# Routing tile by tile beside the output projection, and a first expert that looks up its tokens alone

## What was changed

The second norm works by halves of a tile, and each tile's transposes, router product (router weights stationary, result turned back), choice of four, gates and values stand between the next tiles' w_out products. The tables move to other SBUF addresses. Expert 0 first looks up its tokens only (`tok_done`), then the gates; the overflow list is computed between expert 0's gate/up tiles, and `routed` follows it. GpSimd's program is unchanged but for the count of `h2_norm`.

```diff
             if c < RAW:
-                sp.wait_ge(wo_done, TT)
+                sp.wait_ge(wo_done, 2 * TT)
...
+        std(TT)
         for t in range(TT - 1):
-            std(TT + t)
...
+            h2_turned_out(t)
+            std(TT + t + 1)
+            logits_out(t)
+            if t < TT - 2:
+                gate_exp(t)
+        h2_turned_out(TT - 1)
+        gate_exp(TT - 2)
+        logits_out(TT - 1)
+        tile_hi(0, 1, 0, 0)
+        gate_exp(TT - 1)
+        for c in range(1, XSPL):
             tile_hi(c, 1, c, c)
...
+        def choose(t):
+            dve.wait_ge(lg_turned, t + 1)
+            seq.link(v.tensor_tensor(logits[:, t, :], psX[:, 1, t * E:(t + 1) * E], b_rt[:], ALU.add))
+            seq.link(v.max(top_v[:, t, :], logits[:, t, :]))
+            seq.mark(v.max_index(top_i[:, t, :], top_v[:, t, :], logits[:, t, :]))
+            v.tensor_scalar(gate_e[:, t, :], top_v[:, t, 0:TOPK], top_v[:, t, 0:1], None,
+                            ALU.subtract).then_inc(ge_in, 1)
...
+        def place(t):
+            dve.wait_ge(pos_done, max(t + 1, TT - 1))
+            seq.link(v.tensor_tensor(posm[:, t, 0:E], posb[:, t, :], psA[:, t // (TT - 1), t * E:(t + 1) * E], ALU.add))
+            return v.tensor_scalar(slots[:, t, :], iota[:, 0:P], posm[:, t, 0:1], None, ALU.is_equal)
...
+        mix_norm(0)
+        mix_norm(1)
+        choose(0)
+        seq.mark(weigh(0))
+        mix_norm(2)
+        choose(1)
+        seq.mark(weigh(1))
+        mix_norm(3)
+        choose(2)
+        seq.mark(place(0))
+        seq.mark(place(1))
+        seq.join()
+        place(2).then_inc(early_slots, 1)
+        choose(3)
+        seq.join()
+        place(3).then_inc(slot_ready, 1)
+        dve.wait_ge(tok_done, 1)
+        v.tensor_scalar(gidx[:], psD[:, 0, 0:1], BIG, None, ALU.add).then_inc(tab_ready, 1)
+        seq.mark(weigh(2))
+        weigh(3).then_inc(vals_ready, 1)
...
+        tile_lo(0, 0, 0)
+        turned_lo(xT_hi_s, 1, xT_hi, xT_lo, xT_lo_s)
+        tile_lo(1, 1, 1)
...
+        take_table(0, seq)
...
+        tile_lo(4, 4, 4)
+        dve.wait_ge(pre_done, 1)
...
+        tile_lo(5, 5, 5)
+        tile_lo(0, 6, 6)
+        dve.wait_ge(ovlist_done, 1)
+        v.tensor_copy(ovtab[:], psX[0:1, 1, 260:260 + 2 * OVMAX + 1]).then_inc(routed, 1)
+        tile_lo(1, 7, 7)
         shift_queue(seq)
         take_table(2, seq)
...
+                if j == 0 and t >= 2:
+                    turn_logits(t - 2)
+                if j == 2 and t >= 1:
+                    turn_h2(t - 1)
+            if t >= 1:
+                route(t - 1)
+        turn_h2(TT - 1)
+        turn_logits(TT - 2)
+        pe.wait_ge(wo_evac, 2 * (TT - 1))
+        positions(0)
+        positions(1)
+        route(TT - 1)
+        positions(2)
+        turn_logits(TT - 1)
+        positions(3)
...
         turn_x(0)
+        pe.wait_ge(vals_ready, 1)
+        table(0, 0)
         split_ready(xT_hi_s, xT_lo_s, 1)
-        pe.wait_ge(routed, 1)
         for c in range(GUC):
             gate_up(c, c)
             if c == 0:
+                overflow_counts()
+            if c == 1:
                 table(1, 1)
+            if c == 3:
+                overflow_ranks()
+            if c == 5:
+                overflow_list()
             if c == GUC - 2:
                 pe.wait_ge(tab_ready, 2)
                 table(2, 2)
...
+        pe.wait_ge(routed, 1)
         body(1)
```

More of the change, by code:

```diff
@@ L165, in build @@
     h2T = at("h2T", 128, [P, KT, T])
[L166 to L183, removed]
+    posm = at("posm", 188, [P, TT, E + 2])
+    vals = at("vals", 189, [P, TT, E + 2, 4], F32R)
+    gval = at("gval", 168, [P, TT, E])
+    dval = at("dval", 168.5, [P, TT, E])
+    posb = at("posb", 169, [P, TT, E])
+    member3 = at("member3", 169.5, [P, TT, 3 * E])
+    ovflag = at("ovflag", 171, [3 * E, 1])
+    ovpre = at("ovpre", 171.125, [3 * E, 1])
+    ovhot = at("ovhot", 171.25, [3 * E, OVMAX])
+    top_v = at("top_v", 171.5, [P, TT, 8])
+    top_i = at("top_i", 171.625, [P, TT, 8], U32)
+    top_f = at("top_f", 171.75, [P, TT, 8])
+    gate_e = at("gate_e", 171.875, [P, TT, TOPK])
+    hot = at("hot", 176, [P, 2, 3, E, TOPK])
+    logitsT = at("logitsT", 179, [E, P])
+    logits = at("logits", 179.5, [P, TT, E])
+    gate_s = at("gate_s", 187, [P, TT])
+    gate_r = at("gate_r", 187.125, [P, TT])
+    gates = at("gates", 187.25, [P, TT, TOPK])
     ovtab = at("ovtab", 108, [1, 2 * OVMAX + 1], I32)
@@ L296, in build @@
     h2_norm, h2_turned, h2T_evac, h2_out = S("h2_norm"), S("h2_turned"), S("h2T_evac"), S("h2_out")
-    lg_done, ge_in, ge_exp = S("lg_done"), S("ge_in"), S("ge_exp")
+    lg_done, lg_out, lg_turned = S("lg_done"), S("lg_out"), S("lg_turned")
+    ge_in, ge_exp = S("ge_in"), S("ge_exp")
+    counts_in, early_slots, tok_done, vals_ready = S("counts_in"), S("early_slots"), S("tok_done"), S("vals_ready")
+    counts_done = S("counts_done")
     mem_ready, pos_done, flag_ready, pre_done, ovhot_ready, ovlist_done, routed = (
@@ L518, in _ @@
         for t in range(TT):
-            pool.wait_ge(h2_norm, t + 1)
+            pool.wait_ge(h2_norm, 2 * (t + 1))
             g.dma_start(h2_tiles[t], h2[:, t, :]).then_inc(h2_out, 16)
@@ L768, in tile_hi @@
                 if n == 0:
-                    act.wait_ge(wo_done, TT)
+                    act.wait_ge(wo_done, 2 * TT)
             else:
@@ L775, in step_hi, with h2_turned_out, logits_out, gate_exp @@
             tile_hi(tile_slot(c), tile_uses(i, c), tile_no(i, c), c)
-        for t in range(TT - 1):
-            std(TT + t)
[L780 to L788, removed]
+        def h2_turned_out(t):
+            for half in range(2):
+                act.wait_ge(h2_turned, 2 * t + half + 1)
+                ps = psX[:, 2 + half, :].rearrange("p (k c) -> p k c", k=4)
+                s_.copy(h2T[:, 4 * half:4 * half + 4, t * P:(t + 1) * P], ps).then_inc(h2T_evac, 1)
+        def logits_out(t):
+            act.wait_ge(lg_done, t + 1)
+            if t >= 1:
+                act.wait_ge(lg_turned, t)
+            s_.copy(logitsT[:], psX[0:E, 0, 0:P]).then_inc(lg_out, 1)
+        def gate_exp(t):
+            act.wait_ge(ge_in, t + 1)
+            s_.activation(gate_e[:, t, :], gate_e[:, t, :], ACT.Exp).then_inc(ge_exp, 1)
+        std(TT)
+        for t in range(TT - 1):
+            h2_turned_out(t)
[9 more added lines that the diff above has]
+        for c in range(1, XSPL):
             tile_hi(c, 1, c, c)
@@ L1012, in _ @@
         dve.wait_ge(lnmix_in, 32)
[L1013 to L1017, removed]
-                                       ALU.add).then_inc(wo_evac, 1)
[L1019 to L1022, removed]
+        seq.mark(v.memset(vals[:].bitcast(F32), 0.0))
@@ new lines, in _, with mix_norm @@
+        seq.mark(v.memset(posm[:], -1.0))
+        def mix_norm(t):
+            for half in range(2):
+                cols = slice(512 * half, 512 * (half + 1))
+                dve.wait_ge(wo_done, 2 * t + half + 1)
+                v.scalar_tensor_tensor(h2[:, t, cols], h2[:, t, cols], ALPHA, psA[:, 2 * (t % 2) + half, :], ALU.mult,
+                                       ALU.add).then_inc(wo_evac, 1)
+                dve.wait_ge(wo_evac, 2 * t + half + 1)
+                seq.mark(v.bn_stats(stats[:, t, 6 * half:6 * half + 6], h2[:, t, cols]))
+            seq.join()
+            v.bn_aggr(mv[:, t, :], stats[:, t, :]).then_inc(var_ready, 1)
+            dve.wait_ge(std_ready, TT + t + 1)
+            seq.link(v.reciprocal(rstd[:, t:t + 1], rstd[:, t:t + 1]))
+            for half in range(2):
+                cols = slice(512 * half, 512 * (half + 1))
+                row = h2[:, t, cols]
+                seq.link(v.scalar_tensor_tensor(row, row, mv[:, t, 0:1], lnmix_g[:, cols], ALU.subtract, ALU.mult))
+                v.scalar_tensor_tensor(row, row, rstd[:, t:t + 1], lnmix_b[:, cols], ALU.mult,
+                                       ALU.add).then_inc(h2_norm, 1)
@@ new lines, in _ @@
+        shape = [P, E, TOPK]
+        def choose(t):
[6 more added lines that the diff above has]
+            seq.join()
+            seq.link(v.tensor_copy(top_f[:, t, :], top_i[:, t, :]))
+            seq.link(v.tensor_tensor(hot[:, t % 2, 0], iota[:, 0:E].unsqueeze(2).broadcast_to(shape),
+                                     top_f[:, t, 0:TOPK].unsqueeze(1).broadcast_to(shape), ALU.is_equal))
+            v.tensor_reduce(member3[:, t, 0:E], hot[:, t % 2, 0], AX_X, ALU.add).then_inc(mem_ready, 1)
+            dve.wait_ge(mem_ready, t + 1)
+            seq.mark(v.tensor_scalar(vals[:, t, 0:E, 0], member3[:, t, 0:E], tokcode[:, t:t + 1], None, ALU.mult))
+            seq.mark(v.tensor_scalar(posb[:, t, :], member3[:, t, 0:E], BIG, -BIG, ALU.mult, ALU.add))
@@ new lines, in weigh @@
+        def weigh(t):
+            dve.wait_ge(ge_exp, t + 1)
+            seq.mark(v.tensor_tensor(hot[:, t % 2, 1], hot[:, t % 2, 0],
```

(143 more changed lines are left out.)

## The program it belongs to

```python
h = layer_norm(DEEPNORM_ALPHA * h + mixed @ w_out[l], ln_mix_g[l], ln_mix_b[l])
ffn = moe_ffn(h, w_router[l], ...)       # 512 tokens, 1024 wide
...
logits = (xt @ w_router + b_router).astype(jnp.float32)      # 32 experts
top_val, top_idx = lax.top_k(logits, TOP_K)                  # TOP_K = 4
gates = jax.nn.softmax(top_val, axis=-1)
...
# each expert, on the tokens that chose it:
gu = xb @ w_gate_up[e] + b_gate_up[e]
gate = jnp.minimum(gu[:, :D_FF], SWIGLU_LIMIT)
up = jnp.clip(gu[:, D_FF:], -SWIGLU_LIMIT, SWIGLU_LIMIT)
glu = gate * jax.nn.sigmoid(SWIGLU_ALPHA * gate)
return ((up + 1.0) * glu) @ w_down[e] + b_down[e]
```

## Where the time went without the edit

| | before |
|---|---|
| median of 3 runs | 1929.81 us (1926.93 to 1930.73) |
| the profiled execution | 1928.25 us |
| its span | 1926.6 us |
| TensorE busy (PE) | 1830.2 us, 95% |
| VectorE busy (DVE) | 1387.5 us, 72% |
| ScalarE busy (ACT) | 1081.2 us, 56% |
| GpSimd busy (POOL) | 274.9 us, 14% |
| chain that ended last | PE 91%, DVE 5%, DMA 1%, issue 1%, ACT 1% |

### Its profile

One profiled execution on the slowest core, in us unless ns is written; L12 is line 12 of the kernel. 1 busy time (PEld: TensorE's weight loads), 2 busy tenths in 40 slices (PEclk: granted clock), 3 DMA queues, 4 the chain that ended last, 5 costly groups with the idle time before them and its releaser, 6 DMA issues.

```text
span 1926.6 us, 25983 instructions
## 1 busy us (share of the span) xinstructions
PE 1830.2 (95%) x9168; PEld 1505.0 (78%) x9169; DVE 1387.5 (72%) x1373; ACT 1081.2 (56%) x857; POOL 274.9 (14%) x253
## 2 busy tenths in 40 slices
PE   4999999999999868999999999999999999999984
PEld 4997897778888856888888888888888888888862
DVE  6224523332434467999999999999999999999965
ACT  2423323454412145777777777777777777777750
POOL 2000000000000011212212212212212212212200
PEclk9999999999999878999999999999999999999997
DMA  8322122212231367999999999999999999999945
GB/s 263 96 88 66 56 76 66 66 44 88 88 108 68 136 244 268 342 366 370 353 368 370 351 368 369 350 374 368 353 375 366 356 373 373 344 378 366 351 160 223
DMA packets 139842, 490.59 MB, mean 255 GB/s; under 512 B 20097, under 2 KB 65537, under 8 KB 106514
## 3 DMA queue, kind: packets, MB, share of 16 engines
q1 hardware_dynamic: 119168, 461.40, 64.4%
q0 software_dynamic: 16336, 26.78, 3.9%
q10 hardware_dynamic: 4290, 1.73, 0.4%
HBM read 483.29 MB, written 23.86 MB: 263 GB/s over the span
## 4 chain that ended last, share of the span: by engine, by line
PE 91%; DVE 5%; DMA 1%; issue 1%; ACT 1%; ACTq 0%; DVEq 0%; POOLq 0%
PE psA L1240 21%; PE psA L1242 20%; PE psA L1241 20%; PE psX L1240 6%; PE psX L1241 6%; PE psX L1242 6%; PE psX L1247 4%; DVE wlo L1028 1%; PE psX L1393 1%; PE psX L1379 1%; PE psX L1352 1%; PE psX L1510 1%; PE psA L1445 1%; PE psA L1491 1%; PE psX L1462 1%
## 5 line engine op out<-in xcount | busy, mean ns | idle before, releaser
L1028 DVE TENSOR_TENSOR wlo<-raw,whi 128x2048 fp32r<-128x2048 f32 x384 | 859.7, 2284 | 36.8 <-ACT whi L772 36.7
L772 ACT CAST whi<-raw 128x2048 fp32r<-128x2048 f32 x384 | 727.6, 1911 | 231.7 <-PE psA L1242 218.3
L1240 PE MATMUL psA<-whi,xT_hi 128*128 128x512 f32 x1024 | 407.0, 397 | 2.4 <-issue 2.4
L1242 PE MATMUL psA<-whi,xT_lo 128*128 128x512 f32 x1024 | 400.4, 391 | 0.0
L1241 PE MATMUL psA<-wlo,xT_hi 128*128 128x512 f32 x1024 | 400.3, 391 | 0.0
L1240 PEld LDWEIGHTS psA<-whi,xT_hi 128*128 128x128 f32 x1024 | 193.5, 189 | 41.3 <-issue 2.8
L1242 PEld LDWEIGHTS psA<-whi,xT_lo 128*128 128x128 f32 x1024 | 193.0, 189 | 41.6
L1241 PEld LDWEIGHTS psA<-wlo,xT_hi 128*128 128x128 f32 x1024 | 193.6, 189 | 38.4
L1240 PE MATMUL psX<-whi,aT_hi 128*128 128x512 f32 x512 | 202.7, 396 | 5.8 <-DVE aT_lo L1121 5.8
L1242 PE MATMUL psX<-whi,aT_lo 128*128 128x512 f32 x512 | 200.0, 391 | 0.0
L1241 PE MATMUL psX<-wlo,aT_hi 128*128 128x512 f32 x512 | 200.0, 391 | 0.0
(11 more groups left out here) (288 smaller groups left out, 2394.2 us busy)
## 6 DMA issues: line engine op xcount, KB each, us to landing
raw<-in_w_gate_up SPq DMA_DIRECT2D x256, 1024.0 KB, 7.3
raw<-in_w_down SPq DMA_DIRECT2D x128, 1024.0 KB, 7.1
raw<-in_w_in SPq DMA_DIRECT2D x32, 1024.0 KB, 5.5
yrows<-y_dram SPq DMA_DIRECT2D x4, 2048.0 KB, 14.6
raw<-in_w_gla_proj SPq DMA_DIRECT2D x4, 1024.0 KB, 5.1
raw<-in_w_fox_proj SPq DMA_DIRECT2D x4, 1024.0 KB, 5.1
raw<-in_w_out SPq DMA_DIRECT2D x4, 1024.0 KB, 5.1
xt<-in_x SPq DMA_DIRECT2D x4, 512.0 KB, 8.3
```

The costliest lines, as they stand in the source:

```text
L772: s_.copy(xsplit(c)[0], xraw(slot)).then_inc(hi_ready, 1)
L1028: v.tensor_tensor(lo, xraw(slot), hi.bitcast(F32), ALU.subtract).then_inc(lo_ready, 1)
L1240: mm(dst, sh, mh, start=first, stop=False)
L1242: return mm(dst, sl, mh, start=False, stop=last)
```

## Measured

About level: a run takes 0.26% less time than it did.

| | before | after |
|---|---|---|
| median, 20 runs each | 1930.63 us (1926.80 to 1933.71) | 1925.67 us (1920.26 to 1930.54) |
| ratio to before | | 0.9974, 95% interval 0.9966 to 0.9982 |
| span of the profiled execution | 1926.6 us | 1925.2 us |

The kernel is 5 us (0.26%) faster. The two profiled spans differ by 1.4 us only. One reason stands ahead of the changed code: GpSimd's reload of the rows for the w_out stage began at 601.58 us before and at 604.33 after, in code that is the same. In the six traces of this study it began between 601.58 and 604.74.

A forecast was written before the change was run, and what follows sets the result against it. The prediction took TensorE to wait on one serial chain before expert 0 and be 100% busy afterwards, with DMA at 0.97 leaving little slack. 17.2 us won less 6.5 given back made 10.7: 1919 us, range 1913 to 1925.

The forecast's parts named there:

- What TensorE waits for: Between w_out products and expert 0: one serial chain, 49 us almost without products; what is won before the loop reaches the end.
- The longer product stage: w_out products with routing of tiles 0 to 2 beside them: 5 us longer, ending near 655 us.
- From the last product to the first of expert 0: Tile 3's remaining routing 17 us instead of 39, then 9.5 us from index to first product, which starts near 681.5.
- The late gather: Second gather, within expert 0: issued about 23 us after the first product, landing near 29; 6.5 us more TensorE wait.
- The strongest way to the slower side: Half-tile waits and in-order queues stall w_out products some 3 us a tile, late gather costs 12 us: near 1933 us.

## Looking back

### Why the prediction was right in direction and wrong in size

Forecast were 1919 us and a gain of 10.7; measured were 1925.67 us and 5.0.

**The main cause.** Choosing the experts tile by tile takes 21.4 us out of the serial stretch between the last w_out product and the first product of expert 0 (48.9 to 27.5 us). The products with the routing between them take 6.5 us longer (48.2 to 54.7). A further 10.4 us go back within expert 0, because the second gather, which fetches expert 1's rows, now leaves 23.0 us after the first product instead of 6.8 and takes 9.9 us to bring them; VectorE waits for those rows when it takes the token index of expert 2 (`take_table(2)`), ahead of four conversions and of expert 0's activation. With the gather moved ahead of the wait for the `routed` flag, and nothing else touched, the changed kernel took 1915.72 us, 0.9938 of the kernel before (0.9914 to 0.9962), against 0.9974 for the change as it was made. With the gain loads and the gather of the kernel before held back until 20.9 us after the first product, and nothing else touched, that kernel took 1.0028 of its time.

**What TensorE waits for: right.** The forecast named one serial chain between the w_out products and expert 0, and said that what is won ahead of the loop reaches the end. From the activation's transposes to the end it is 1191.8 us before and 1192.1 after, and 1192.5 when the gather goes first and the activation is turned 9.1 us sooner after the first product. DMA at 0.96 of its time did not absorb it.

**The longer product stage: 5 us forecast, 6.5 measured.** Terms named were two router tiles at 1.8 us each, one more set of transposes and two small ones. The stage got two more sets of transposes and not one: before, only the set at 637.18 stands between the products; after, those at 625.53, 640.32 and 655.11, 1.04 us each. With two router tiles of 1.93 us and two small turns of 0.24, the rows add up to 6.4 us. The last w_out product was taken 54.7 us after GpSimd's reload of the rows instead of 48.2, in each of the four traces with this order.

**From the last product to the first of expert 0: 26.5 us forecast, 27.5 measured.** The index came 17.5 us behind the last product (17 forecast), and the first product 10.0 us behind the index (9.5 forecast). The second half microsecond is the first gather's: from the index to the transposes of its rows it is 5.1 us before (689.17 to 694.28) and 5.6 after (676.58 to 682.17). From those transposes to the first product it is 4.4 us in both, so table 0, which TensorE now computes there in 0.99 us, costs nothing.

**The late gather: the step that failed, by its size.** The forecast had its mechanism and its issue time right (23 us after the first product), and put the landing at 29, so about 6 us under way. It took 9.9, until 32.9 us after the first product. From VectorE's writing of `didx`, the first thing it does once the rows are there, to the activation's transposes it is 13.6 us in both kernels (721.18 to 734.79 before, 719.45 to 733.06 after), so each microsecond of landing is one of time: 6.5 us forecast as given back, 10.4 measured, the missing 3.9. The line of the kernel before:

```profile
721.18 0.15 DVE L1102 TENSOR_SCALAR didx<-small 128x1 uint32<-128x1 f32 x1
```

The two gain loads of 512 KB stood ahead of the gather in GpSimd's queue, and the gather's rows landed 0.6 us after those of the second load; with the loads behind it, the gather took 7.5 us and the whole kernel 0.9955 of before. The forecast put all of the 6.5 us into TensorE's wait for the activation. That wait grew from 9.60 to 11.69 us only; 5.18 us more are a wait for the gathered rows, and the rest is work of TensorE that now stands in the stretch.

**The sum.** Forecast +5.2 - 22.4 + 6.5 = -10.7 us; by the traces +6.5 - 21.4 + 10.4 = -4.5 us; the medians give -5.0. The three misses (1.3, 1.0 and 3.9 us) all point the same way. The range of 1913 to 1925 ended 0.67 us short of the median. The forecast gives no working for its 6 us under way; in the kernel before the same gather took 4.4 us at a DMA share of 0.30, and in the changed kernel it met a share of 0.79.

**The strongest way to the slower side** named stalls of 3 us per product tile and a late gather that costs 12 us. The gather cost 10.4, near that; the stalls did not come: TensorE is busy without a gap from 620 us to the last w_out product, and its first wait for the norm stands at 662.86.

### What to carry to other kernels

When work is moved behind a flag, look up everything that waits for that flag. Here a gather and two loads waited for `routed` only because they stood behind it in GpSimd's order, and the late flag with them took 10.4 of the 14.9 us away that the front had won. An engine with one order of work passes such a wait on: what stands in front of the critical operation in VectorE's queue is part of the critical path. Taking one piece away (with the conversions ahead of table 2) need not help, if the other piece, here the gather, grows in the same run from 9.9 to 16.8 us. Size a small transfer by what stands ahead of it and what runs beside it at its new time, not by the time that it took at its old one.

### What the runs showed of the hardware

The same gather of up to 128 rows of 4 KB took very different times from issue until its rows were there. Part of the time is GpSimd's own instruction, the rest comes behind it.

| us | from issue to rows | GpSimd's instruction | behind it | GB/s of the core meanwhile |
|---|---|---|---|---|
| kernel before | 4.4 | 1.05 | 3.3 | 64 |
| changed, gather first | 8.1 | 3.08 | 5.0 | 279 |
| changed, gather ahead of the gains | 7.5 | 2.32 | 5.2 | 343 |
| changed (gain loads ahead of it) | 9.9 | 1.41 | 8.5 | 303 |
| before, gains and gather late | 7.2 | 1.05 | 6.1 | 256 |
| changed, conversions first | 16.8 | 10.21 | 6.6 | 386 |

With the gather ahead of the gain loads the part behind the instruction is 3.3 us shorter than with the loads ahead of it, at more traffic. The 10.21 us instruction of the longest case ended 0.95 us after VectorE's last conversion; that the conversions held it up is likely and was not tested. The quietest case, in a window from issue to landing in the kernel before:

```profile
705.40:709.80 4.40, 4.40 (x21) 3.65 (x20) 3.16 (x2) 2.29 (x3) 1.05 (x1) 1.00 0.30 64
```

Here the DMA share is 0.30; in the changed kernel it was 0.79, and with the conversions first 0.98.

The Trainium skill, page "DMA: Bandwidth & Descriptors", section "Issuing engines are not separate DMA queues", says that transfers started by different engines end up on the same 16 DMA engines and interleave. These traces agree as far as they go: with the gather first, only weight tiles issued by SyncE were under way beside it, and its rows came 5.0 us behind the instruction at a DMA share of 0.69, against 3.3 us at 0.40 in the kernel before. No run changed the weight tiles alone.
